# An attention gate projected feature-major and multiplied in behind the output transpose

### Which function is being tuned?

```python
hn = rmsnorm(h, norm_in[layer])
proj = jnp.einsum('bsd,de->bse', hn, w_in[layer])          # (4, 4096, 6656), D = 2048
q, k, v, g_attn, cb, cc, cx, g_conv = jnp.split(proj, split_idx, axis=-1)
attn = gqa_attention(q, k, v, q_norm[layer], k_norm[layer], tables) * jax.nn.silu(g_attn)
conv = short_conv(cb, cc, cx, conv_w[layer], conv_b[layer]) * jax.nn.silu(g_conv)
mixed = jnp.concatenate([attn, conv], axis=-1)             # 1024 + 1024 columns
h = h + jnp.einsum('bse,ed->bsd', mixed, w_out[layer])
# behind the one layer: rmsnorm(h, norm_final)
```

### What was edited?

The gate's projection swaps its operands. Before, for each of the four 128-token tiles, 16 matmuls had the tokens as stationary operand and 128 gate columns streaming (`token_major`); now each of the 16 weight chunks is stationary and 512 tokens stream past it, so the gate comes out with features on partitions. The gate is therefore multiplied in behind the transpose: `normalise` multiplies by the reciprocal softmax sum alone, and the read of the transposed output becomes a product with the gate. The gate's buffers are held until that product (`v_ma` instead of `v_og`), and the load of the third residual tile waits for the last product.

```diff
             sp.wait_ge(v_og, NBLK)
+            sp.wait_ge(v_ma, NBLK)
             load_xo(2)
...
             def gate_project(k, bank, half):
                 if half == 0:
                     pe.wait_ge(d_wga, 16 * (k // NQB + 1))
-                ins = token_major(WGA, k, bank, half)
+                for kc in range(2 * half, 2 * half + 2):
+                    ins = pe.matmul(out=PS[:, bank, :], lhsT=WGA[:, kc, :], rhs=HN[:, k % NQB, kc, :],
+                                    start=(kc == 0), stop=(kc == KC - 1))
                 if half == 7:
                     ins.then_inc(s_ga, 1)
...
             def gate_tanh(k, bank):
                 act.wait_ge(s_ga, k + 1)
                 if k >= 2:
-                    act.wait_ge(v_og, k - 1)
+                    act.wait_ge(v_ma, k - 1)
...
                 ch_wait()
-                dve.wait_ge(v_gate, k + 1)
                 if k > 0:
                     dve.wait_ge(s_ot, k)
                 for qt in range(4):
                     o = PS[:, 4 + qt // 2, (qt % 2) * 256:(qt % 2) * 256 + 128]
-                    ins = dve.scalar_tensor_tensor(out=OG[:, qt, :], in0=o, scalar=RL[:, c + qt:c + qt + 1],
-                                                   in1=GATE[k % 2][:, qt * 128:(qt + 1) * 128],
-                                                   op0=ALU.mult, op1=ALU.mult)
+                    ins = dve.tensor_scalar(out=OG[:, qt, :], in0=o, scalar1=RL[:, c + qt:c + qt + 1],
+                                            scalar2=None, op0=ALU.mult)
                 ins.then_inc(v_og, 1)

             def ot_copy(k, bank):
                 h, qb = divmod(k, NQB)
                 dve.wait_ge(s_ot, k + 1)
-                dve.tensor_copy(out=MIX[:, h, qb * 512:(qb + 1) * 512],
-                                in_=PS[:, bank, :].bitcast(BF16)[:, 0:512]).then_inc(v_ma, 1)
+                dve.wait_ge(v_gate, k + 1)
+                dve.tensor_tensor(out=MIX[:, h, qb * 512:(qb + 1) * 512], in0=PS[:, bank, :].bitcast(BF16)[:, 0:512],
+                                  in1=GATE[k % 2], op=ALU.mult).then_inc(v_ma, 1)
```

### What did one profiled run look like?

The page is one execution under the profiler, slowest core; times in us unless marked ns, Lnnn a source line. Parts: engine busy times, 40 slices in busy tenths (PEclk is TensorE's granted clock), DMA queues, the critical chain, the costliest instruction groups (busy, mean ns, idle before and its releaser), DMA issues.

```text
span 1600.1 us, 35642 instructions; the slowest of 8 cores (1595.5 to 1600.1 us)
## 1 busy us (share of the span) xinstructions
PE 1528.1 (95%) x13904; PEld 970.5 (61%) x13904; DVE 581.8 (36%) x1185; ACT 815.3 (51%) x1170; POOL 115.0 (7%) x172
## 2 busy tenths in 40 slices
PE   3899999999999999999999999999999999999997
PEld 2455555666666667666676666766667666444443
DVE  3676668412321333124321243123322333233333
ACT  3555444355566556655666556655565666211111
POOL 1111111000000000000000000000000001000000
PEclk9899999999999999999999999999999999999999
DMA  9844552111110211211031321121103136333433
GB/s 246 197 154 147 133 162 81 34 28 34 34 22 8 47 21 28 48 21 21 8 67 21 61 47 24 26 47 22 22 8 67 21 61 144 118 143 150 158 141 122
DMA packets 27527, 117.84 MB, mean 74 GB/s; under 512 B 3426, under 2 KB 5730, under 8 KB 19042
## 3 DMA queue, kind: packets, MB, share of 16 engines
q1 hardware_dynamic: 17428, 79.86, 14.4%
q0 software_dynamic: 9936, 35.69, 13.0%
HBM read 134.45 MB, written 16.78 MB: 95 GB/s over the span
## 4 chain that ended last, share of the span: by engine, by line
PE 90%; DVE 4%; issue 2%; DMA 2%; ACT 1%; DVEq 0%; SPq 0%; POOLq 0%; ACTq 0%; POOL 0%
PE PS L462 27%; PE PS L495 14%; PE PS L614 14%; PE PS L482 13%; PE PS L437 12%; PE PS L409 6%; DVE OGQ L882 2%; PE PS L389 2%; DMA MIX<-x_own 1%; DMA MIX<-gin 1%; ACT PG L742 1%; PE PS L431 1%; PE PS L424 0%; PE PS L469 0%; DVE GT L919 0%
## 5 line engine op out<-in xcount | busy, mean ns | idle before, releaser
L742 ACT ACTIVATE PG<-PS,SMALL 128x1024 bf16<-128x1024 f32 x512 | 569.2, 1113 | 420.2 <-PE PS L482 417.7
L462 PE MATMUL PS<-HN,WR 128*128 128x512 bf16 x1792 | 451.7, 379 | 0.0
L495 PE MATMUL PS<-V,PG 128*128 128x129 bf16 x4096 | 316.7, 220 | 18.4 <-DVE OGQ L882 15.1
L495 PEld LDWEIGHTS PS<-V,PG 128*128 128x128 bf16 x4096 | 265.7, 97 | 102.9 <-issue 28.9
L437 PEld LDWEIGHTS PS<-WQA,HN 128*128 128x128 bf16 x4096 | 251.4, 98 | 57.2 <-issue 0.6
L462 PEld LDWEIGHTS PS<-HN,WR 128*128 128x128 bf16 x1792 | 170.5, 98 | 186.4
L437 PE MATMUL PS<-WQA,HN 128*128 128x128 bf16 x4096 | 274.1, 220 | 0.0
L614 PE MATMUL PS<-HN,MIX 128*128 128x512 bf16 x768 | 176.2, 379 | 0.0
L482 PE MATMUL PS<-QT,KT 128*128 128x512 bf16 x512 | 152.6, 380 | 1.4 <-DVE QT L864 1.4
L482 PE MATMUL PS<-OGQ,KT 128*128 128x512 bf16 x512 | 152.3, 379 | 0.0
L614 PEld LDWEIGHTS PS<-HN,MIX 128*128 128x128 bf16 x768 | 75.2, 98 | 90.6
(11 more groups left out here) (112 smaller groups left out, 1156.8 us busy)
## 6 DMA issues: line engine op xcount, KB each, us to landing
WR<-wcv POOLq DMA_DIRECT2D x28, 512.0 KB, 5.5
MIX<-x_own SPq DMA_DIRECT2D x11, 1024.0 KB, 7.3
MIX<-x_oth SPq DMA_DIRECT2D x11, 1024.0 KB, 4.9
WQA<-x_own SPq DMA_DIRECT2D x10, 1024.0 KB, 5.4
TAB<-tabq SPq DMA_DIRECT2D x32, 256.0 KB, 3.4
HN<-wout POOLq DMA_DIRECT2D x12, 512.0 KB, 13.0
WR<-x_own SPq DMA_DIRECT2D x6, 1024.0 KB, 4.8
WQA<-x_oth SPq DMA_DIRECT2D x5, 1024.0 KB, 5.3
```

The costliest lines, as they stand in the source:

```text
L462: ins = pe.matmul(out=PS[:, conv_bank(n), :], lhsT=WC[w_home(wi)][:, kc, :], rhs=HN[:, b, kc, :], start=(kc == 0), stop=(kc == KC - 1))
L495: ins = pe.matmul(out=PS[:, 4 + qt // 2, (qt % 2) * 256:(qt % 2) * 256 + 129], lhsT=PT[e % 3][:, i, qt * 128:(qt + 1) * 128], rhs=V1[:, h ...
L742: act.activation(out=PT[e % 3], in_=PS[:, 2 * (e % 2):2 * (e % 2) + 2, :], func=AF.Exp, bias=NEGB, scale=1.0).then_inc(a_ex, 1)
```

### How long did it take before?

| | us |
|---|---|
| time, median of three runs | 1602.32 |
| profiled execution: its time / span of its slowest core | 1601.63 / 1600.1 |
| busy: TensorE matmuls (PE) | 1528.1 (95%) |
| busy: ScalarE (ACT) | 815.3 (51%) |
| busy: VectorE (DVE) | 581.8 (36%) |
| chain that ended last: share of PE | 90% |
| chain that ended last: share of the normalising (DVE, OGQ, L882) | 2% |
| VectorE's copy of the transpose (L890), mean of one in the blocks | 0.425 |
| mean granted TensorE clock of that core | 0.994 |

### Faster or slower?

About level: a run takes 0.38% less time than it did.

The kernel after takes 1595.79 us (median of nine runs) against 1601.64 us of the kernel before in runs beside it; the ratio is 0.9962, with a 95% interval of 0.9952 to 0.9972. It is 5.85 us faster: faster, as forecast, and inside the range, but by little more than half of the 10.6 us of the sum. In some executions one die runs at a lower granted TensorE clock (0.85 in one of 1818.1 us, against 0.99 and more) and takes longer; ratios leave those out, and where a median and a ratio disagree, the ratio counts.

What follows compares the result with a forecast made beforehand. The prediction took TensorE to be the limit through the attention blocks. It summed 3.8 us from the gate's matmuls and 6.8 us from the normalising wait to 10.6 us less, giving 1592 us, range 1586 to 1599 us.

Steps and rivals of the forecast that it cites:

- Feature-major matmuls stream the same columns with a smaller fixed cost: Gate projection on TensorE: four 512-column matmuls replace 16 of 128, saving 0.03 us per 16, about 3.8 us over 32 blocks.
- The four normalising multiplies get shorter without the gate as second tensor: VectorE's four accumulator reads per block: one-tensor form saves 53 ns each, 0.21 us for four, about 6.8 us over 32 blocks.
- TensorE's wait for the normalised output shrinks: TensorE's 28 waits, 15.1 us, for the read that frees the accumulator: shorter multiplies take about 6.8 us off.
- The longer read of the transposed output stays off the path: VectorE's 425 ns copy becomes a 687 ns product, 0.26 us a block more; TensorE needs it only some 3.5 us later.
- The strongest way to end slower: Multiplies no shorter, longer product delaying the bank: 8.4 us paid against 3.8 saved, about 1607 us; slower by over 0.2%: 0.05.

### Why the direction was right and the size was not

The main cause of the gain: TensorE sets the time through the 32 attention blocks (90% of the chain that ended last runs over it, before and after), and the change takes 0.12 us a block off its stream and 0.06 to 0.07 us a block off a wait in it. Both parts were measured on the stretch from the first normalising multiply of block 0 to the last of block 31, which took 1026.1 us before and 1020.4 after. The first is the fixed cost of 48 matmuls a block, each with its weight load: with the gate's projection alone put back to 64 matmuls of 128 columns, the stretch grew to 1024.1 us on the five cores on which TensorE made no unexplained stop, 3.7 us more. The second is one wait instruction on VectorE, between the reciprocal of the softmax sums and the four normalising multiplies, that had been met long before: put back alone it made the stretch 1022.2 us, 1.8 more, and moved out of the way in the kernel before it took 2.4 us off there. These two differ because in one or two blocks VectorE's gap at that place is longer than in the others (0.35 to 0.61 us), and the edits changed that; the wait itself is 31 x 0.067 = 2.1 us. Together 3.7 + 2.1 = 5.8 us, all of the gain.

- *Feature-major matmuls stream the same columns with a smaller fixed cost, 0.12 us a block, 3.8 us in all.* Right: 64 matmuls of 128 columns held TensorE for 3.57 us, 16 of 512 for 3.47, and with this part alone put back the stretch over 31 blocks was 3.7 us longer. The Trainium skill, "TensorE: Matmul & The Clock Gate", section "Wait — 56ns, not 53.3ns?", gives a start-to-start time of 55.6 ns at 128 columns and 215.7 ns at 512 at the 2.4 GHz clock. By that, 64 x 55.6 - 16 x 215.7 = 107 ns a block, an estimate. The trace comes close, at a granted clock of 1.00 through the blocks: 3.7 us over 31 blocks, 0.12 us a block.
- *The four normalising multiplies get shorter without the gate as second tensor, 53 ns each, 6.8 us in all.* This is the step that failed: the term of 6.8 us was 0. They took 343 ns after and 344 before, 1.13 us for four in both. The estimate came from two operations of 512 elements that read SBUF, 540 ns with one tensor and 752 with two, and carried their difference over to a read of 128 elements of f32 from PSUM, where there is no such difference: there the second tensor rode along for nothing. Whether memory or length makes that so was not tried. The Trainium skill, "VectorE: DVE Perf Modes", section "Why PSUM operands drop a tier", says that an f32 operand in PSUM keeps an operation at one element a cycle; the trace fits that, with 343 ns for the one-tensor form and 344 for the two-tensor form.
- *TensorE's wait for the normalised output shrinks.* Right, but for a cause that was not in the sum, and by 2.0 us (15.1 to 13.1) where 6.8 had been put. The change also took a wait out of the gap between reciprocal and multiplies, and the gap fell from 0.24 to 0.18 us. The wait had been met long before and cost 0.06 to 0.07 us all the same, at a place where TensorE waits for VectorE. That some 2.1 us came where 6.8 had been put is luck: the sum had no such term, and without it the kernel would have gained 3.7 us.
- *The longer read of the transposed output stays off the path.* Right: it grew from 425 to 692 ns, VectorE was busy 8 us more, and with a plain copy in its place, the gate left out, the kernel took 1595.81 us against 1595.79.
- *The strongest way to end slower, at about 1607 us, was multiplies no shorter and the longer read in the path of every block.* Its first half came true, its second did not.

With 3.8 us for the matmuls and 2.1 for the wait in place of 6.8, the same sum gives 5.9 us and about 1596 us.

### What carries over to other kernels?

A shorter form of an operation is to be costed from a row with the same memory, type and size; here a difference of 212 ns between forms that read 512 elements from SBUF said nothing about a read of 128 from PSUM. Where another engine waits for a short chain of dependent operations, count the waits that stand inside the chain as well, and put those that are met early ahead of the chain's own long wait, where the engine idles anyway: in the kernel before, that alone took 2.4 us off the blocks. The wait on the transposes still stands in the chain; by the same price it is worth some 2 us more, an estimate from 31 x 0.067, which was not tried. Work may be moved onto an engine for nothing if the place where it lands is one that no other engine waits for: the read of the transposes grew from 425 to 692 ns in every block, and the time did not change.

### What did the hardware show that was not expected?

- A wait that has long been met costs time: 0.06 to 0.07 us of VectorE between two dependent operations (gap 0.24 or 0.25 us with it, 0.17 or 0.18 without, with either form of the multiply; 0.11 us in the first block after, which lacks a second such wait), 1.8 to 2.4 us over 31 blocks.
- One or two of the 32 gaps between the reciprocal and the multiplies were longer than the rest in each kernel, by 0.17 to 0.37 us, in the same blocks on every core (0.61 us in two blocks before, 0.60 us in one with the wait put back). The cause stays open.
- A multiply of 128 f32 elements from PSUM took 344 ns with a second tensor from SBUF and 343 ns without it.
- TensorE stopped on some cores for 0.2 to 1.7 us at a time with nothing to wait for, in the kernels with the token-major gate and 35,642 or 35,643 instructions; the three kernels with 32,571 or 32,603 showed no such stop within the blocks. One profile of each is little to go by. The queue of kind "instruction" moved 1.90 MB in the former and 1.70 MB in the latter, so the loading of instructions is a candidate; it was not tried, and the cause stays open.
